# Down projections: order of the last units, place of the fourth weight sum and of the raw weights

## The chip, the cores and the metric

One core of a Trainium2 chip runs the whole kernel in one launch. The metric is the device time of one execution in microseconds. Engines: TensorE (PE) multiplies, VectorE (DVE) and ScalarE (ACT) work on tiles, GpSimd (POOL) here sets memory and issues DMAs, SyncE (SP) issues most DMAs.

## The reference

One decoder layer on 256 tokens of width 1024, in float32:

```python
h = h + 0.5 * swiglu(rmsnorm(h, ffn1_norm), ffn1_w_gu, ffn1_w_down)
h = h + hybrid_mixer(rmsnorm(h, mix_norm), w_in, ...)     # w_in: 1024 x 3088
h = h + 0.5 * swiglu(rmsnorm(h, ffn2_norm), ffn2_w_gu, ffn2_w_down)
h = h + sigmoid(rmsnorm(h, ple_norm) @ w_ple_gate) * (p @ w_ple_proj)
out = rmsnorm(h, final_norm)
# swiglu(x, w_gu, w_down): gate, up = split(x @ w_gu); (silu(gate) * up) @ w_down
```

The down projection is the last product of a SwiGLU: 256 x 2816 by 2816 x 1024. It stands twice, in FFN 0 and FFN 1.

## The kernel before, in words

**Units.** All weights pass through units of up to 4 chunks of 128 rows by 512 columns (1 MB), numbered 0 to 101 in the order in which TensorE uses them. For each unit SP loads the raw float32 weights into a ring of four places (`raw`), ScalarE copies them rounded to fp32r (`w_hi`, the high half, L1313), VectorE subtracts (`w_lo`, the low half, L1717), and TensorE does three matmuls per tile: high by high, high by low, low by high (L776). `w_hi` and `w_lo` have rings of four places too: the copy of unit v waits until TensorE is through with unit v - 4 (`unit_done`). Semaphores `hi_ready` and `lo_ready` count the halves in order of units, so ScalarE and VectorE take the units in TensorE's order; each engine's other work stands between them in an order written out by hand.

**The down projection.** The first 1024 of the 2816 rows are done by Strassen's method in Winograd's form: seven half products s0 to s6 of 4 chunks (12 matmuls each). Four quarters of the weights are loaded raw: 11 and 12 into places of the ring, 21 and 22 into buffers of their own (`raw_d`). Four of the products need sums of the quarters (`down_sum`, L1894, on VectorE, counted by `w_sums`); sum 3 leads to s5. The other rows are ordinary units n(column half, index): n00 to n03 and n10 to n13, 24 matmuls for two row tiles, 12 for the short n03 and n13. The order is `DOWN_ITEMS` (L79): n00 s0 n01 s1 n02 s2 n03 s3 s6 s4 n10 s5 n11 n12 n13. s4, s5 and the n1 units add to the same two banks of PSUM, which ScalarE sets from the banks of s0 and s3 (`down_seeded`).

**Behind s6.** VectorE adds the first half of the columns into the residual `h` (`more_resid`, L1899, four parts, and `resid`, L1725) and transposes it in blocks (`h_squares`, L1753); GpSimd writes it to DRAM and reads it back (`h_turn`, L695 and L698); ScalarE and VectorE make the halves of the transposed `h` from that (`h_part`, L1351 and L1789), which the next stage multiplies. When n13 is done, `last_rows` (L1777) does the same for the second half of the columns. The next stage is the input projection W_in behind FFN 0 (units 40 to 51, the first two on the first half of `h`, the next two on the second), and the PLE projection (units 96 and 97, two chunks each) and the gate (98 to 101) behind FFN 1. In FFN 0 VectorE and ScalarE also prepare constants of the mixer in the middle of the tail (L2036, L2040; L1474, L1476), and ScalarE takes the squares for the norm (L1324).

**SP** issues the loads in one order and waits ahead of each for the place it needs, `free(u)` being that the low half of unit u - 4 is made. In the tail it waits for n02's low half and loads n11, for n03's and loads n10, then for all four sums (`w_sums`), n12, n13, and the units of the next stage. Unit 6 of W_in waits on SP until the second half of `h` is back.

Of the kernel before, what the change touches and what calls it, by code (L numbers as in the profile page):

```python
# [32 lines left out]
N = 512  # L33
RING = 4
CH = 4
# [17 lines left out]
U_DOWN = [25, 81]  # L53
U_WIN = 40
# [22 lines left out]


DOWN_ITEMS = [("n", 0, 0), ("s", 0), ("n", 0, 1), ("s", 1), ("n", 0, 2), ("s", 2), ("n", 0, 3), ("s", 3), ("s", 6),  # L79
              ("s", 4), ("n", 1, 0), ("s", 5), ("n", 1, 1), ("n", 1, 2), ("n", 1, 3)]  # L80
DITEM = {item: d for d, item in enumerate(DOWN_ITEMS)}
LAST_ITEM = {b: ITEM["n", b, 1] for b in (2, 3, 4, 5, 8, 9, 10)} | {SIX: ITEM["s", 5], SEVEN: ITEM["s", 6]}

# [33 lines left out]
def chunks_of(u):  # L117

    for d in U_DOWN:
        if d <= u < d + 15:  # L120
            item = DOWN_ITEMS[u - d]
            return DOWN_CH[item[2]] if item[0] == "n" else CH
    return 2 if U_PROJ <= u < U_GATE else CH
# [3 lines left out]
D_UNITS = {U_DOWN[f] + DITEM["s", j]: (f, j) for f in range(2) for j in range(7)}  # L127


def loads_of(u):  # L130

    return sum(v not in S_UNITS and v not in D_UNITS for v in range(u % RING, u + 1, RING))


def h_backs(i):
# [79 lines left out]
def build(nc, x, p, ffn1_norm, ffn1_w_gu, ffn1_w_down, mix_norm, w_in, w_gk_up, b_gk, gla_out_norm,  # L215
# [6 lines left out]
    with ctx:  # L222
# [270 lines left out]
        def raw_of(u):  # L493

            if u in D_UNITS:
                f, j = D_UNITS[u]
                return down_quad(f, ("11", "11", "11", "12", "21", "22", "22")[j])
            if u in S_UNITS:
                f, j = S_UNITS[u]
                return quad(f, ("11", "11", "11", "12", "21", "11", "22")[j])  # L500
            return raw[:, u % RING, :chunks_of(u) * N]

        GU_W = [ffn1_w_gu, ffn2_w_gu]
        DOWN_W = [ffn1_w_down, ffn2_w_down]
# [3 lines left out]
        def _(sp):  # L508
# [20 lines left out]
            def unit(w, c0, col, u, wait=True):  # L529

                if wait:
                    free(u)
                nk = chunks_of(u)
                slot = u % RING
                wv = w.rearrange("(c p) f -> p c f", p=P)
                dst = raw[:, slot, :nk * N].rearrange("p (k f) -> p k f", k=nk)
                for a in range(2):
                    r = slice(a * nk // 2, (a + 1) * nk // 2)
                    sp.dma_start(dst[:, r, :], wv[:, c0 + r.start:c0 + r.stop, col:col + N]
                                 ).then_inc(raw_in[slot], 16)  # L540

            def ffn(f):
                U = U_GU[f]
                if f:
                    for q in range(4):
                        pair_unit(f, q)
                for kh in range(2):
                    gu_unit(f, 2, kh)
                if f:
                    i = H_TRIPS.index((2, 1))  # L550
                    sp.wait_ge(h_out, 16 * (i + 1))
                    for j in range(2, 4):
                        sp.dma_start(h_in[32 * j:32 * j + 32, :].rearrange("p (i e) -> p i e", i=4),
                                     bass.AP(tensor=h_dram.tensor, offset=2 * P * j, ap=[[2 * N, 32], [64 * N, 4], [1, 2 * P]])
                                     ).then_inc(h_back_sp, 16)
                    sp.wait_ge(h_back, h_backs(i))
                    sp.wait_ge(h_back_sp, 32)
                gu_unit(f, 3, 0)
                sp.wait_ge(lo_ready, U + 4)
                gu_quad(f, "11")  # L560
                gu_unit(f, 3, 1)
                sp.wait_ge(lo_ready, U + 6)
                gu_quad(f, "12")
                gu_unit(f, 4, 0)
                sp.wait_ge(sT_set, 2 * f + 1)
                gu_quad(f, "22")
                gu_unit(f, 4, 1)
                gu_quad(f, "21")
                for kh in range(2):
                    gu_unit(f, 5, kh)  # L570
                for b in range(8, NB):
                    for kh in range(2):
                        gu_unit(f, b, kh)

                D0 = U_DOWN[f]

                def down_n(n, i, wait=True):
                    unit(DOWN_W[f], KC + CH * i, n * N, D0 + DITEM["n", n, i], wait)

                def down_q(q):  # L580
                    w = DOWN_W[f].rearrange("(c p) f -> p c f", p=P)
                    c0, n = (0, KC // 2)[int(q[0]) - 1], 2 - int(q[1])
                    dst = down_quad(f, q).rearrange("p (k f) -> p k f", k=CH)
                    for a in range(2):
                        sp.dma_start(dst[:, 2 * a:2 * a + 2, :], w[:, c0 + 2 * a:c0 + 2 * a + 2, n * N:(n + 1) * N]
                                     ).then_inc(dquad_in[q], 16)

                down_n(0, 0)
                free(D0 + 1)
                down_q("11")  # L590
                down_n(0, 1)
                free(D0 + 3)
                down_q("12")
                down_n(0, 2)
                sp.wait_ge(unit_done, D0)
                down_q("22")
                down_n(0, 3)
                down_q("21")
                sp.wait_ge(lo_ready, D0 + DITEM["n", 0, 2] + 1)
                down_n(1, 1, False)  # L600
                sp.wait_ge(lo_ready, D0 + DITEM["n", 0, 3] + 1)
                down_n(1, 0, False)
                sp.wait_ge(w_sums, 8 * f + 8)
                down_n(1, 2)
                down_n(1, 3)

            xv = x.rearrange("(m p) d -> p m d", p=P)

# [31 lines left out]
            piece(6)  # L640
            pair_unit(0, 3)
            ffn(0)
            for i, (b, kh) in enumerate(WIN_UNITS):
                if i == 6:
                    sp.wait_ge(h_back, 128)
                if i == 10:
                    sp.wait_ge(nat_back, 128)
                unit(w_in, CH * kh, WIN_BLOCKS[b][1], U_WIN + i)
            for v, (n, kh) in enumerate([(0, 1), (1, 1), (0, 0), (1, 0)]):
                unit(w_out, CH * kh, n * N, U_WOUT + v)  # L650
            sp.wait_ge(pr_back, 64 * MH // 2)
            ffn(1)
            for n in range(2):
                unit(w_ple_proj, 0, n * N, U_PROJ + n)
            for i, (n, kh) in enumerate(GATE_UNITS):
                unit(w_ple_gate, CH * kh, n * N, U_GATE + i)

# [116 lines left out]
        def _(pe):  # L774
# [159 lines left out]
            def down_product(f, j):  # L934


                u = U_DOWN[f] + DITEM["s", j]
                slot = u % RING
                bank = [bank_a, bank_d, bank_b, bank_c, down_acc(f, 1, 0), down_acc(f, 1, 1), bank_b][j]

                def lhs(k):
                    if j in (0, 4, 5):
                        c, m = [(0, 0), (4, 0), (4, 1)][(0, 4, 5).index(j)]
                        return from_aT(c + k, m)
                    i, r = (1, 2, 3, 6).index(j), slice(k * P, (k + 1) * P)
                    return sT_hi[:, i, r], sT_lo[:, i, r]

                pe.wait_ge(lo_ready, u + 1)
                if j == 1:
                    pe.wait_ge(bank_set, 1)  # L950
                    pe.wait_ge(sT_lo_set, 2 * f + 2)
                if j == 2:
                    pe.wait_ge(down_seeded, 4 * f + 1)
                if j == 3:
                    pe.wait_ge(down_seeded, 4 * f + 2)
                if j == 4:
                    pe.wait_ge(down_seeded, 4 * f + 4)
                for k in range(CH):
                    l_hi, l_lo = lhs(k)
                    ins = exact3(bank, l_hi, l_lo, w_hi[:, slot, k * N:(k + 1) * N], w_lo[:, slot, k * N:(k + 1) * N],  # L960
                                 j < 2 and k == 0, j < 4 and k == CH - 1 or j == 6 and k == CH - 1)
                ins.then_inc(unit_done, 1)
# [53 lines left out]
            def ffn(f):  # L1016
# [10 lines left out]
                for d, item in enumerate(DOWN_ITEMS):  # L1027
# [6 lines left out]
                    if n == 0:  # L1034

                        pe.wait_ge(act_lo, NB * f + min(2 * i + 6, NB))
                    if n == 1 and i == 3:
                        pe.wait_ge(acc_read, 2 * B_DOWN[f] + 2)
                        last_down(u, B % 2)
                    else:  # L1040
                        unit(u, u % RING, B % 2, from_aT, KC + CH * i, DOWN_CH[i], n == 0 and i == 0, i == 3)
# [246 lines left out]
        def _(act_e):  # L1288
            A = nc.scalar.activation

            def split(v):
# [14 lines left out]
                    else:  # L1306
                        act_e.wait_ge(w_sums, 8 * f + (1, 2, 3, 5).index(j) + 1)
                else:
                    act_e.wait_ge(raw_in[slot], 32 * loads_of(v))
                if v >= RING:  # L1310
                    act_e.wait_ge(unit_done, v - (RING - 1))
                hi = pj_hi[:] if v == U_PROJ + 1 else w_hi[:, slot, :nk * N]
# [386 lines left out]
        def _(dve):  # L1699
# [213 lines left out]
            def ffn(f):  # L1913
# [92 lines left out]
                for d in range(13):  # L2006
# [8 lines left out]
                        act_squares(1, NB, p_nat)  # L2015
                    if d == 3:
                        part(10)
                    if d == 5:
                        down_sum(f, 3)
                    if d == 7:  # L2020
                        if f == 1:
                            act_part(1, NB, 0, pT_lo[:], pT_hi[:])
# [2 lines left out]
                        more_resid(f, 1, bank_d)  # L2025
                        dve.wait_ge(down_seeded, 4 * f + 4)
                        more_resid(f, 1, bank_c)
                        dve.wait_ge(unit_done, D0 + DITEM["s", 6] + 1)
                        more_resid(f, 0, bank_b)
                        resid(2 * f + 1, 0, 0.5)  # L2030
                        h_squares(f)
                    if f == 0 and d == 10:
                        for q in range(3):
                            dve.wait_ge(consts_hi, q + 1)
# [364 lines left out]
```

## Time and profile before

| | |
|---|---|
| median of 3 runs | 506.83 us (505.78 to 507.43) |
| profiled execution | 506.1 us, span 504.3 us |
| TensorE busy | 493.4 us, 98% of the span, 2418 matmuls |
| VectorE busy | 428.7 us, 85% |
| ScalarE busy | 313.9 us, 62% |
| GpSimd busy | 102.9 us, 20% |
| DMA | 120.33 MB, mean 239 GB/s |
| TensorE's mean granted clock | 0.997 |

A matmul of 512 columns shows 0.39 us in the records, though the next one starts 0.23 us later; so the idle time in brackets, counted from the end in the records, is somewhat less than the time between the starts would give. A bracket behind a row is the engine's idle time just before it and what ended it. The timeline merges rows of one kind ("x2"). q1 is the queue of SP's DMAs, q0 that of GpSimd's. FFN 0's down projection lies near 126 to 184 us, FFN 1's near 411 to 470.

### The profile page before, as it was taken

To read this page: it belongs to the slowest core of one execution; us is meant where nothing else is said; L and a number is where in the kernel's file an instruction comes from. 1 tells how busy PE (TensorE), PEld (TensorE's weight loads), DVE (VectorE), ACT (ScalarE), POOL (GpSimd) and SP (SyncE) were. 2 spreads that over 40 slices of the span, in tenths; PEclk is the share of its full clock that TensorE was granted. 3 is DMA by queue.
4 is the path that set the end of the run, shared out by engine and by line. 5 is a ranking of instruction groups with operands and counts; after the bars stand their busy time and mean duration, and the time that the engine had idled before them with its cause. 6 is when DMAs were issued, how large, how long until landed. Compare 5 with 4: busy or idle time off the path is not lost.

```text
span 504.3 us, 6585 instructions
## 1 busy us (share of the span) xinstructions
PE 493.4 (98%) x2418; PEld 401.4 (80%) x2418; DVE 428.7 (85%) x525; ACT 313.9 (62%) x391; POOL 102.9 (20%) x191
## 2 busy tenths in 40 slices
PE   8999999999999989999999999999999999999994
PEld 5888888888888778887787888888888888878873
DVE  4899998879999966788986779898977999996965
ACT  4885564664657466777774564638565545773747
POOL 1303222224310202130321010222222441202200
PEclk9999999999999999999999999999999999999998
DMA  8979667987785797849365948883698778449702
GB/s 264 378 252 384 207 209 240 282 290 251 253 259 173 224 366 228 338 130 360 98 217 194 317 146 283 277 266 108 196 332 275 264 236 283 132 156 281 293 22 83
DMA packets 77295, 120.33 MB, mean 239 GB/s; under 512 B 6190, under 2 KB 44760, under 8 KB 77136
## 3 DMA queue, kind: packets, MB, share of 16 engines
q1 hardware_dynamic: 67776, 93.34, 55.7%
q0 software_dynamic: 9184, 26.25, 15.3%
q8 instruction: 19, 0.31, 0.2%
q10 hardware_dynamic: 304, 0.33, 0.2%
q14 instruction: 12, 0.10, 0.1%
HBM read 107.56 MB, written 13.91 MB: 241 GB/s over the span
## 4 chain that ended last, share of the span: by engine, by line
PE 70%; DVE 16%; DMA 6%; issue 4%; ACT 1%; POOL 1%; SPq 0%; DVEq 0%; ACTq 0%
PE acc L776 58%; PE turn L776 7%; DVE w_lo L1717 6%; PE side L776 4%; DMA act_dram<-act_sq 2%; DVE raw L1894 2%; DMA act_in<-act_dram 1%; DVE h L1899 1%; DVE a_loT L1799 1%; DMA raw<-in_ffn_w_gu 1%; DVE raw_d L1894 1%; DMA h_dram<-h_sq 1%; DVE sT_lo L1863 1%; POOL act_in L684 1%; PE turn L816 1%
## 5 line engine op out<-in xcount | busy, mean ns | idle before, releaser
L1717 DVE TENSOR_TENSOR w_lo<-raw,w_hi 128x2048 fp32r<-128x2048 f32 (+1 forms) x88 | 194.7, 2224 | 26.3 <-ACT w_hi L1313 26.0
L1313 ACT ACTIVATE w_hi<-raw 128x2048 fp32r<-128x2048 f32 (+1 forms) x88 | 163.2, 1865 | 61.7 <-PE acc L776 31.5
L776 PE MATMUL acc<-w_hi,hT_hi 128*128 128x512 f32 x432 | 169.9, 394 | 1.7 <-issue 1.3
L776 PE MATMUL acc<-w_hi,hT_lo 128*128 128x512 f32 x432 | 168.2, 390 | 0.0
L776 PE MATMUL acc<-w_lo,hT_hi 128*128 128x512 f32 x432 | 168.1, 390 | 0.0
L776 PEld LDWEIGHTS acc<-w_hi,hT_hi 128*128 128x128 f32 x432 | 81.0, 188 | 21.4 <-issue 3.7
L776 PEld LDWEIGHTS acc<-w_hi,hT_lo 128*128 128x128 f32 x432 | 81.1, 188 | 17.1
L776 PEld LDWEIGHTS acc<-w_lo,hT_hi 128*128 128x128 f32 x432 | 81.1, 188 | 16.5 <-DVE w_lo L2249 0.4
L684 POOL DMA_DIRECT2D act_in<-act_dram x92 | 50.1, 551 | 107.0 <-DMA act_dram<-act_sq 84.1
L776 PE MATMUL acc<-w_hi,a_hiT 128*128 128x512 f32 x128 | 50.1, 391 | 1.5 <-DVE w_lo L1717 1.5
L776 PE MATMUL acc<-w_lo,a_hiT 128*128 128x512 f32 x128 | 49.9, 390 | 0.0
L776 PE MATMUL acc<-w_hi,a_loT 128*128 128x512 f32 x128 | 49.8, 389 | 0.0
L1376 ACT ACTIVATE silu_g<-acc,rstd 128x256 f32<-128x256 f32 x36 | 15.1, 472 | 48.8 <-PE acc L776 43.3
L679 POOL DMA_DIRECT2D act_dram<-act_sq x23 | 12.9, 563 | 86.4 <-DVE act_sq L1909 86.2
L776 PEld LDWEIGHTS acc<-w_hi,a_hiT 128*128 128x128 f32 x128 | 24.0, 188 | 7.3 <-DVE w_lo L1717 2.4
L776 PEld LDWEIGHTS acc<-w_hi,a_loT 128*128 128x128 f32 x128 | 24.0, 188 | 5.1
L776 PEld LDWEIGHTS acc<-w_lo,a_hiT 128*128 128x128 f32 x128 | 24.0, 188 | 4.9
L695 POOL DMA_DIRECT2D h_dram<-h_sq x5 | 2.8, 555 | 96.4 <-DVE h_sq L1753 96.4
L1827 DVE SCALAR_TENSOR_TENSOR act<-acc,rstd,silu_g 128x256 f32<-128x256 f32 x36 | 15.7, 480 | 3.4 <-ACT silu_g L1376 3.4
L1909 DVE STREAM_TRANSPOSE act_sq<-act 128x256 f32<-128x256 f32 x44 | 16.9, 424 | 0.9 <-DMA act_dram<-act_sq 0.6
L1359 ACT ACTIVATE a_hiT<-act_in 128x512 fp32r<-128x512 f32 x22 | 13.6, 619 | 3.7 <-DMA act_in<-act_dram 3.7
L776 PE MATMUL turn<-w_hi,sT_hi 128*128 128x512 f32 x40 | 15.6, 389 | 0.0
(276 smaller groups left out, 645.8 us busy)
## 6 DMA issues: line engine op xcount, KB each, us to landing
raw<-in_ffn_w_gu SPq DMA_DIRECT2D x74, 512.0 KB, 5.4
raw<-in_ffn_w_down SPq DMA_DIRECT2D x32, 512.0 KB, 4.9
raw<-in_w_in SPq DMA_DIRECT2D x24, 512.0 KB, 7.4
act_dram<-act_sq POOLq DMA_DIRECT2D x23, 256.0 KB, 4.9
act_in<-act_dram POOLq DMA_DIRECT2D x92, 64.0 KB, 3.9
raw_s<-in_ffn_w_gu SPq DMA_DIRECT2D x8, 512.0 KB, 7.8
raw_d<-in_ffn_w_down SPq DMA_DIRECT2D x8, 512.0 KB, 6.8
raw<-in_w_out SPq DMA_DIRECT2D x8, 512.0 KB, 5.3
```

Of the source, the lines that this page charges most:

```text
L679: pool.dma_start(act_dram[g % 2], act_sq[:]).then_inc(act_out, 16)
L684: pool.dma_start(act_in[32 * j:32 * j + 32, g % 2, :].rearrange("p (i e) -> p i e", i=4), bass.AP(tensor=act_dram.tensor, offset=g % 2 * P ...
L776: return nc.tensor.matmul(o, lhsT, rhs, start=start, stop=stop, skip_group_check=True)
L816: return nc.tensor.transpose(o, src, ident[:k, :k])
L1313: A(hi, raw_of(v), ACT.Copy).then_inc(hi_ready, 1)
L1359: A(dst.rearrange("p j (m i e) -> p (j m) i e", m=M, i=4), act_in[:, par, :].rearrange("p (i k e) -> p k i e", i=4, k=4), ACT.Copy).then_i ...
L1376: A(silu_g[:, m, :], gate_src(f, b, m)[:, 0:FB], ACT.Silu, scale=rstd[:, 2 * f, m:m + 1]).then_inc(silu_ready, 1)
L1717: V.tensor_tensor(lo, raw_of(v), hi.bitcast(F32), ALU.subtract).then_inc(lo_ready, 1)
L1799: V.tensor_tensor(lo.rearrange("p j (m i e) -> p (j m) i e", m=M, i=4), act_in[:, par, :].rearrange("p (i k e) -> p k i e", i=4, k=4), hi. ...
L1827: V.scalar_tensor_tensor(out=act[:, m, :], in0=gate_src(f, b, m)[:, FB:N], scalar=rstd[:, 2 * f, m:m + 1], in1=silu_g[:, m, :], op0=ALU.mu ...
L1894: V.tensor_tensor(out, a, b, ALU.subtract).then_inc(w_sums, 1)
L1909: ins = V.transpose(view(act_sq[:], [[P, 4], [64, 2], [1, 32]], 32 * m), view(src[:, m, :], [[32, 4], [P, 2], [1, 32]]))
```

## The change

TensorE's order of the tail becomes s3 s6 n10 n11 s4 s5 n12 n13. ScalarE and VectorE make the halves in that order. The wait for the set banks moves from s4 to n10. s6 goes to the first n0 bank instead of `bank_b`, so the residual reads `bank_b` without waiting for s6. On VectorE `down_sum(f, 3)` moves from its place behind s6's low half to behind `h_squares`. Raw weights: n10 goes to n02's place, n11 to n03's, n12 to that of quarter 12 (after s3's low half), n13 to n11's, the first unit of the next stage to that of quarter 11 (after all sums), the second to n10's. SP then waits for the low half of the first unit of the next stage before it goes on.

```diff
-DOWN_ITEMS = [..., ("n", 0, 3), ("s", 3), ("s", 6),
-              ("s", 4), ("n", 1, 0), ("s", 5), ("n", 1, 1), ("n", 1, 2), ("n", 1, 3)]
+DOWN_ITEMS = [..., ("n", 0, 3), ("s", 3), ("s", 6),
+              ("n", 1, 0), ("n", 1, 1), ("s", 4), ("s", 5), ("n", 1, 2), ("n", 1, 3)]
...
+RAW_SLOT = {U_DOWN[f] + d: (U_DOWN[f] + slot) % RING for f in range(2)
+            for d, slot in ((DITEM["n", 1, 0], 0), (DITEM["n", 1, 2], 3), (len(DOWN_ITEMS), 1))}
+def raw_slot(u):
+    return RAW_SLOT.get(u, u % RING)
 def loads_of(u):
-    return sum(v not in S_UNITS and v not in D_UNITS for v in range(u % RING, u + 1, RING))
+    return sum(v not in S_UNITS and v not in D_UNITS and raw_slot(v) == raw_slot(u) for v in range(u + 1))
...
+            def win_unit(i, wait=True):
+                b, kh = WIN_UNITS[i]
+                unit(w_in, CH * kh, WIN_BLOCKS[b][1], U_WIN + i, wait)
+            def first_next(f):
+                if f:
+                    unit(w_ple_proj, 0, 0, U_PROJ, False)
+                else:
+                    win_unit(0, False)
+            def second_next(f):
+                if f:
+                    unit(w_ple_proj, 0, N, U_PROJ + 1, False)
+                else:
+                    win_unit(1, False)
...
                 down_q("21")
                 sp.wait_ge(lo_ready, D0 + DITEM["n", 0, 2] + 1)
+                down_n(1, 0, False)
+                sp.wait_ge(lo_ready, D0 + DITEM["n", 0, 3] + 1)
                 down_n(1, 1, False)
-                sp.wait_ge(lo_ready, D0 + DITEM["n", 0, 3] + 1)
-                down_n(1, 0, False)
+                sp.wait_ge(lo_ready, D0 + DITEM["s", 3] + 1)
+                down_n(1, 2, False)
+                sp.wait_ge(lo_ready, D0 + DITEM["n", 1, 1] + 1)
+                down_n(1, 3, False)
                 sp.wait_ge(w_sums, 8 * f + 8)
-                down_n(1, 2)
-                down_n(1, 3)
+                first_next(f)
+                second_next(f)
+                sp.wait_ge(lo_ready, D0 + len(DOWN_ITEMS) + 1)
...
-            for i, (b, kh) in enumerate(WIN_UNITS):
+            for i in range(2, len(WIN_UNITS)):
...
-                unit(w_in, CH * kh, WIN_BLOCKS[b][1], U_WIN + i)
+                win_unit(i)
...
-            for n in range(2):
-                unit(w_ple_proj, 0, n * N, U_PROJ + n)
...
-                bank = [bank_a, bank_d, bank_b, bank_c, down_acc(f, 1, 0), down_acc(f, 1, 1), bank_b][j]
+                bank = [bank_a, bank_d, bank_b, bank_c, down_acc(f, 1, 0), down_acc(f, 1, 1),
+                        down_acc(f, 0, 0)][j]
...
-                if j == 4:
-                    pe.wait_ge(down_seeded, 4 * f + 4)
...
+                    if n == 1 and i == 0:
+                        pe.wait_ge(down_seeded, 4 * f + 4)
...
-                    if d == 5:
-                        down_sum(f, 3)
...
                         more_resid(f, 1, bank_c)
-                        dve.wait_ge(unit_done, D0 + DITEM["s", 6] + 1)
                         more_resid(f, 0, bank_b)
                         resid(2 * f + 1, 0, 0.5)
                         h_squares(f)
+                        down_sum(f, 3)
```

## Rows read from the trace of the kernel before

**Rows 1.** 140 to 168 us: length; busy PE, PEld, DVE, ACT, POOL; clock, DMA

```profile
140.00:168.00 28.00, 27.36 (x121) 22.34 (x121) 27.73 (x22) 20.62 (x22) 1.11 (x3) 1.00 0.61 207
```

**Rows 2.** timeline of TensorE, first FFN: start, duration, instruction, idle time before it

```profile
158.87 0.39 PE L776 MATMUL acc<-w_hi,a_hiT 128*128 128x512 f32 x1
...
167.83 0.50 PE L776 MATMUL acc<-w_hi,a_hiT 128*128 128x512 f32 x1 [0.64 <-DVE w_lo L1717]
...
185.76 0.47 PE L776 MATMUL acc<-w_hi,hT_hi 128*128 128x512 f32 x1 [1.28 <-issue]
...
197.72 0.45 PE L776 MATMUL acc<-w_hi,hT_hi 128*128 128x512 f32 x1
```

**Rows 3.** timeline of TensorE, second FFN and the gate behind it

```profile
453.46 0.50 PE L776 MATMUL acc<-w_hi,a_hiT 128*128 128x512 f32 x1 [0.87 <-DVE w_lo L1717]
...
482.53 0.50 PE L776 MATMUL acc<-w_hi,hT_hi 128*128 128x512 f32 x1 [0.15 <-DVE hT_lo L1789]
```

**Rows 4.** timeline of VectorE, end of the first FFN

```profile
157.87 2.29 DVE L1717 TENSOR_TENSOR w_lo<-raw,w_hi 128x2048 fp32r<-128x2048 f32 x1
...
165.52 2.25 DVE L1717 TENSOR_TENSOR w_lo<-raw_d,w_hi 128x2048 fp32r<-128x2048 f32 x1
167.69 4.48 DVE L1717 TENSOR_TENSOR w_lo<-raw,w_hi 128x2048 fp32r<-128x2048 f32 x2
172.09 0.69 DVE L2036 TENSOR_TENSOR lrw_pad<-lrw,lrw_pad 128x128 fp32r<-128x128 f32 x3
...
173.26 1.23 DVE L1717 TENSOR_TENSOR w_lo<-raw,w_hi 128x1024 fp32r<-128x1024 f32 x1
...
181.26 2.29 DVE L1717 TENSOR_TENSOR w_lo<-raw,w_hi 128x2048 fp32r<-128x2048 f32 x1 [4.30 <-ACT w_hi L1313]
183.48 2.18 DVE L1789 SCALAR_TENSOR_TENSOR hT_lo<-h_in,gains,hT_hi 128x128 fp32r<-128x128 f32 x8
```

**Rows 5.** timeline of ScalarE, end of the first FFN

```profile
155.05 1.92 ACT L1313 ACTIVATE w_hi<-raw 128x2048 fp32r<-128x2048 f32 x1 [1.74 <-DMA raw<-in_ffn_w_down]
...
161.48 0.69 ACT L1474 ACTIVATE lrw_pad<-lrw 128x128 fp32r<-128x128 f32 x3
...
164.29 0.63 ACT L1324 ACTIVATE junk<-h 128x512 bf16<-128x512 f32 x1 [1.82 <-DVE h L1725]
...
165.68 2.85 ACT L1313 ACTIVATE w_hi<-raw 128x2048 fp32r<-128x2048 f32 x2
172.72 1.92 ACT L1313 ACTIVATE w_hi<-raw 128x2048 fp32r<-128x2048 f32 x1 [4.19 <-DMA raw<-in_w_in]
...
196.39 1.71 ACT L1351 ACTIVATE hT_hi<-h_in,gains 128x256 fp32r<-128x256 f32 x4 [1.37 <-DMA h_in<-h_dram]
```

**Rows 6.** timeline of SP's DMA issues, at the start of two weight streams

```profile
167.80 0.89 SPq L539 DMA_DIRECT2D raw<-in_w_in  x2
...
457.84 3.44 SPq L539 DMA_DIRECT2D raw<-in_w_ple_gate  x5
```

**Rows 7.** GpSimd's DMA issues that read back from DRAM, and the wait before

```profile
137.31 2.17 POOL L684 DMA_DIRECT2D act_in<-act_dram  x4 [6.54 <-DMA act_dram<-act_sq]
...
191.78 2.18 POOL L698 DMA_DIRECT2D h_in<-h_dram  x4 [2.60 <-DMA h_dram<-h_sq]
...
476.64 2.22 POOL L698 DMA_DIRECT2D h_in<-h_dram  x4 [4.16 <-DMA h_dram<-h_sq]
```

**Rows 8.** DMA view, 178 to 185 us: packets, rate; issues, KB each, landing

```profile
DMA packets 1476, 2.85 MB, mean 407 GB/s; under 512 B 84, under 2 KB 84, under 8 KB 1476
...
raw<-in_w_in SPq DMA_DIRECT2D x2, 512.0 KB, 5.1
```

**Rows 9.** DMA queues (packets, MB), 130.20 to 137.31, then 471.93 to 476.64 us

```profile
q1 hardware_dynamic: 982, 1.86, 75.6%
...
q1 hardware_dynamic: 363, 0.68, 37.6%
q0 software_dynamic: 144, 0.52, 27.2%
```

More of the change, by code:

```diff
@@ L500, in raw_of @@
                 return quad(f, ("11", "11", "11", "12", "21", "11", "22")[j])
-            return raw[:, u % RING, :chunks_of(u) * N]
+            return raw[:, raw_slot(u), :chunks_of(u) * N]
         GU_W = [ffn1_w_gu, ffn2_w_gu]
@@ L533, in unit @@
                 nk = chunks_of(u)
-                slot = u % RING
+                slot = raw_slot(u)
                 wv = w.rearrange("(c p) f -> p c f", p=P)
@@ L1308, in split @@
                 else:
-                    act_e.wait_ge(raw_in[slot], 32 * loads_of(v))
+                    act_e.wait_ge(raw_in[raw_slot(v)], 32 * loads_of(v))
                 if v >= RING:
```

## The prediction

> **What bounds the kernel now.** I read the granted clock first: 1.00 in the stretch at issue, so no step below is a clock effect [rows 1]. Then the busy time of the engines in the tail of the first down projection (140 to 168 us): TensorE 27.36 of 28.00 us and VectorE 27.73 [rows 1]. TensorE carries the time, and VectorE, which makes the low half of each weight unit, has no reserve there. Then TensorE's timeline, for the places where it stops: 0.64 us ahead of s5 at 167.83, released by a low half, and 1.28 us ahead of the first W_in unit at 185.76 [rows 2]. The second is marked as issue, but VectorE's last h_part piece ends at 183.48 + 2.18 = 185.66 [rows 4], 0.1 us earlier, so that is what ended it. h_part was late because VectorE had waited 4.30 us for the high half of W_in unit 1 at 181.26 [rows 4]. In the second FFN the same places cost 0.87 us ahead of s5 and 0.15 us ahead of the gate's second half [rows 3]. So 2.9 us of stalls stand near the change. Last, what follows: after two W_in units (11 us) and eight small products TensorE starts unit 2 at 197.72 without an idle bracket [rows 2], and it needs h_part of the second half of h: ScalarE starts that at 196.39, ended by the return of h from DRAM [rows 5], 1.3 us ahead. That trip is thus as late as TensorE can bear already.
>
> **Order of products and the fourth sum, first FFN.** No matmul, half or sum is added or dropped; their places move. Product s6 goes to another bank at equal cost. Up to s6, which ends at 158.87 [rows 2], nothing changes. Then n10 and n11 run ahead of s4 and s5. From 167.83 to 184.48 (185.76 less the idle 1.28) there are 72 matmuls, 0.23 us each [rows 2], so a unit is 5.5 us, a half product or the short unit n13 2.75: n11 at 164.4, s4 at 169.9, s5 at 172.65, n12 at 175.4, n13 at 180.9, end 183.65.
>
> VectorE: a low half takes 2.2 us (two from 167.69 to 172.09 [rows 4]). n11's load now has the place of n10's, so its copy starts at 155.05 [rows 5] and its low half at 157.0; n10's started at 157.87 [rows 4]. From there to s5's at 165.52 lie the residual and the transposes, 7.65 us [rows 4]: the fourth sum starts at 164.65 and ends at 166.85. s4's low half ends at 169.05 (0.85 us of cover), s5's at 171.25 (1.4 us).
>
> The moved sum has a price on ScalarE: the copy of s5 waits there for 166.85, and behind it in order stand the constants, the squares and the copies of n12 and n13. From 161.48 to 165.68, less 1.82 idle, the constants and squares take 2.4 us [rows 5]. So s5's copy ends at 168.75, n12's copy runs from 171.15 to 173.05 and VectorE idles 1.8 us. n12's low half ends at 175.25 (0.15 us of cover). Constants on VectorE 1.17 (172.09 to 173.26 [rows 4]), n13 1.1, W_in units 0 and 1 4.4, h_part 2.18: n13 177.5, unit 0 179.7, unit 1 181.9, h_part 184.1. W_in starts at 184.2 rather than 185.76. **The stretch alone gains 1.5 us**; the 1.28 stall shrinks to 0.6.
>
> **Loads, and where the gain meets the next limit.** SP: n12 leaves earlier (at s3's low half), n13 about as before, W_in 0 and 1 right behind the sum, at 166.9 instead of 167.80 for the first [rows 6]. Their arrival is covered: the first 1 MB took from 167.80 [rows 6] to 172.72 [rows 5], and unit 0 is wanted at 173.9. Unit 1 is wanted at 177.9; before, its copy ended near 181.26 [rows 4] and so began near 179.3, but it left behind n11's low half at 169.9, and now 2 us earlier: 177.3, a thin cover (third rival). W_in 2 uses unit 0's place and waits, with 3 to 5 behind it on SP, for unit 0's low half: 179.75. Before, the loads were running through 178 to 185 at 407 GB/s, 2.85 MB [rows 8]. Now units 2 to 5 (eight loads of 512 KB [rows 8], 4.19 MB) all leave from 179.75. A unit needs 4.9 us from issue to use, 2.6 of them at 407 GB/s; of the other 2.3 I count 1.8 ahead of the data, so the stream runs from 181.6 on.
>
> h's second half goes out behind h_part: before at 191.78 - 2.60 - 0.56 = 188.62 [rows 7], now 1.5 earlier, at 187.1. By then 5.5 us x 0.407 = 2.25 MB have moved and 1.94 MB are queued, 4.8 us of DMA time. What a queue does to such a write: alone the 0.52 MB write takes 3.16 us from issue to the read back [rows 7]. In the gate it took 4.72 us (476.64 - 4.16 - 0.56 = 471.92 [rows 7]) while the loads moved 0.68 MB [rows 9], 1.67 us at 407 GB/s: 1.55 us more, 93% of it. The 0.26 MB write of 130.2 took 7.1 us [rows 7] while loads moved 1.86 MB [rows 9], 4.6 us: at least 3.9 more. Bounds for the hold here: 1.3 us (the write's 0.52 MB doubled by equal sharing) and 4.8 (all that is queued). I take 3.5, nearer the upper end, as both rows lie there, and below it, since any earlier stream or later write shortens the queue. The read back leaves at 187.1 + 3.16 + 3.5 = 193.8 rather than 191.78, 2.0 us late; it then has the DMA to itself, as before. h_part follows, and W_in unit 2 moves from 197.72 to 199.7. **First FFN: +2.0 us** (-0.2 to +3.3); TensorE waits some 3 us there. Behind it the kernel shifts as a whole.
>
> The Trainium skill (DMA: Bandwidth & Descriptors, Queues, rings and completion order) states that each DMA engine goes round-robin between the queues that have work, a packet at a time. The trace speaks against equal shares, by the 7.1 us above. By that rule this FFN would come out at -0.2 us instead of +2.0; it is the first rival below.
>
> **Second FFN.** The 0.87 us ahead of s5 [rows 3] go: VectorE has no constants to make, and n12 and n13 have over 1 us of cover. The FFN ends 0.9 us earlier. But the four gate units now wait for the low half of the first PLE unit, whose copy waits for s4's end: 452.6 (453.46 less the idle) + 5.5 for n11 = 458.1, then copy and the VectorE queue (n12, n13 ahead), about 461.6. Before they left at 457.84 [rows 6]. 4.19 MB from 463.3 at 407 GB/s; at 471.0, when h goes out, about 1.06 MB remain instead of 0.68, 2.6 us. With 2.3 us of hold the read back leaves at 476.5 against 476.64. **Second FFN: -0.1 us** (-1.0 to +0.3).
>
> **Sum.** The profiled execution took 506.1 (span 504.3 and 1.8 around it). 506.1 + 2.0 - 0.1 = 508.0. The median of the runs, 506.83, is 0.7 above it, so on its scale 508.8.
>
> **Rivals.** First, **equal sharing**: the writes are held 1.3 us only. First FFN -0.2; second: read back at 471.0 + 3.16 + 1.3 = 475.5, no longer late, so the full -0.9 and the 0.15. Sum -1.25, 505.6: not slower. For it: in the gate the write's 0.52 MB and the loads' 0.68 MB moved in the same 4.7 us [rows 9]. Against: the hold there was nearly the whole of the loads' time. It decides if the read back of h leaves by 191.8.
>
> Second, **no collision**: units 2 to 5 have left the queue when h goes out, as VectorE reaches unit 0's low half nearly 5 us earlier than I count (ScalarE's wait then holds up nothing). Both gains stand: -1.5 and -1.0, 504.3 on the scale of the medians. For it: VectorE's idle time of 1.8 us is my working, not a row. Against: it is not 5 us, the copy of s5 can't precede the sum, and the rest is queued in order.
>
> Third, **the stall only moves**: n12's low half, with 0.15 us of cover, or unit 1's load comes 1 us late, and W_in gains less than 1 us. The write then goes out 1 us later into a queue 1 us shorter: the first FFN still ends at about +1.5 to +2, 508.5. It changes the path, hardly the sum.
>
> **How the numbers follow.** About 0.3% (1.5 us) is what can be told from no change. Forecast with the third rival: 0.58; 0.06 of it falls within 0.3%, holds under 3 us. Equal sharing: 0.27, of which 0.07 is faster by more. No collision: 0.15, 0.13 faster. So faster 0.20, same 0.28, slower 0.52. The range runs from 505.0 (beyond the value of equal sharing, and short of no collision) to 510.2 (the upper bounds of the hold, +3.3 and +0.3 on 506.83, less their rare meeting).
>
> **What would show it.** Right: s5 and n11 without an idle bracket; W_in's start near 184; a DMA gap around 175 to 180 and loads at full rate until about 192; the read back of h near 194; an idle bracket of some 3 us on TensorE ahead of W_in unit 2, released by h_part; in the gate the read back near 476.5. Wrong: a read back at or before 191.8, W_in unit 2 before 197.7, or an idle bracket elsewhere in the tail, ahead of n10 or s4, which would make VectorE's order the cause.

## The result and the profile after

The changed kernel takes 514.77 us (median of 4 runs, 513.86 to 516.91), the kernel before 506.3 in the runs beside it: a ratio of 1.0171, interval 1.0133 to 1.0210. It is slower, as forecast, but by some 8 us instead of 2. The profiled execution took 513.86 us, the shortest of the four; its span is 512.1 against 504.3: 7.8 us to account for.

The page of the kernel after: span, busy time of the engines, and TensorE's costliest group with the idle time ahead of it.

```profile
span 512.1 us, 6583 instructions
...
PE 494.6 (97%) x2418; PEld 401.9 (78%) x2418; DVE 429.1 (84%) x525; ACT 314.1 (61%) x391; POOL 102.9 (20%) x191
...
L807 PE MATMUL acc<-w_hi,hT_hi 128*128 128x512 f32 x432 | 170.6, 395 | 7.9 <-DVE hT_lo L1821 7.1
```

The number of matmuls is unchanged, and 7.1 us of waits for the low half of the transposed h (h_part, now L1821) are new (before, 0.15). TensorE's timeline of the kernel after, in the two tails (n10, n12, start of W_in, W_in unit 2, second half of the gate), shows where they stand; [rows 2, 3] are the same places before.

```profile
159.91 0.50 PE L807 MATMUL acc<-w_hi,a_hiT 128*128 128x512 f32 x1 [1.43 <-ACT acc L1499]
...
177.25 0.50 PE L807 MATMUL acc<-w_hi,a_hiT 128*128 128x512 f32 x1 [0.42 <-DVE w_lo L1749]
...
186.11 0.47 PE L807 MATMUL acc<-w_hi,hT_hi 128*128 128x512 f32 x1 [0.37 <-issue]
...
202.26 0.79 PE L807 MATMUL acc<-w_hi,hT_hi 128*128 128x512 f32 x1 [4.06 <-DVE hT_lo L1821]
...
490.32 0.50 PE L807 MATMUL acc<-w_hi,hT_hi 128*128 128x512 f32 x1 [3.03 <-DVE hT_lo L1821]
```

W_in unit 2 starts at 202.26 instead of 197.72, **4.54 us late**. GpSimd's timeline after (L726 writes h, L729 reads it back; L775 and L777 are the two steps of a small bias row) answers to [rows 7]:

```profile
139.95 0.53 POOL L775 DMA_DIRECT2D bias_row_dram<-bias_row  x1
145.22 0.57 POOL L777 DMA_DIRECT2D bias_skew_dram<-bias_row_dram  x1 [4.75 <-DMA bias_row_dram<-bias_row]
...
188.98 0.56 POOL L726 DMA_DIRECT2D h_dram<-h_sq  x1 [16.66 <-DVE h_sq L1785]
196.41 2.18 POOL L729 DMA_DIRECT2D h_in<-h_dram  x4 [6.88 <-DMA h_dram<-h_sq]
...
476.84 0.56 POOL L726 DMA_DIRECT2D h_dram<-h_sq  x1 [13.69 <-DVE h_sq L1785]
483.89 2.22 POOL L729 DMA_DIRECT2D h_in<-h_dram  x4 [6.49 <-DMA h_dram<-h_sq]
```

From the issue of h's write to the read back it is 196.41 - 188.98 = 7.43 us, against 3.16 before. I call what the trip takes beyond these 3.16 us the hold: here 4.27 us. In the gate the trip is 7.05, a hold of 3.89, against 1.56 before. SP's issues show why loads were in the way: both streams leave a few us ahead of the write (before [rows 6], the first pair left at 167.80 and the rest one place at a time; the gate's at 457.84).

```profile
181.74 4.22 SPq L548 DMA_DIRECT2D raw<-in_w_in  x8
...
468.38 4.24 SPq L548 DMA_DIRECT2D raw<-in_w_ple_gate  x8
```

The DMA queues of the kernel after while the write was under way, 188.98 to 196.41 and then 476.84 to 483.89 (packets, MB, share), beside [rows 9]:

```profile
q1 hardware_dynamic: 1050, 2.02, 77.4%
q0 software_dynamic: 144, 0.52, 17.3%
...
q1 hardware_dynamic: 974, 1.86, 68.3%
```

The first trip in two parts, 188.98 to 192.8 and 192.8 to 196.41, shows where the hold sits:

```profile
q1 hardware_dynamic: 692, 1.35, 103.8%
...
q1 hardware_dynamic: 358, 0.67, 49.5%
q0 software_dynamic: 144, 0.52, 35.5%
```

No packet of the write (q0) ran until 193.2, 4.2 us behind the issue; then its 144 ran within some 2.6 us, among those of the loads (q1). Before, the first ran 1.1 us behind the issue, and the 144 took some 1.4 us. From the last packet to the read back it is some 0.6 us in both. So about 3 us of the hold lie ahead of the write's first packet and about 1.2 in its data, and nothing to speak of behind it.

Behind the wait of 4.06 us the clock was low. Windows of the kernel after (length; busy PE, PEld, DVE, ACT, POOL; granted clock as a share of 2.4 GHz; DMA):

```profile
202.00:204.00 2.00, 1.74 (x4) 1.45 (x5) 2.00 (x8) 1.97 (x4) 0.00 (x0) 0.52 1.01 335
204.00:206.00 2.00, 2.00 (x7) 1.52 (x7) 1.99 (x1) 2.00 (x2) 0.57 (x1) 0.63 0.99 362
206.00:208.00 2.00, 2.00 (x11) 1.62 (x10) 1.97 (x1) 0.00 (x0) 0.00 (x0) 1.00 1.06 399
```

From the first matmul of unit 2 to the small products behind it, it is 209.37 - 202.26 = 7.11 us, before 203.25 - 197.72 = 5.53: **1.6 us** lost at a granted clock of 0.52 and 0.63 (near the lower of its two levels, 1.2 GHz, for much of the stretch). Up to here the shift is 4.54 + 1.6 = 6.1. The gate's second half starts at 490.32 against 482.53, 7.8 late, so the second FFN adds **1.7**. Sum: 4.54 + 1.6 + 1.7 = 7.8, the whole difference.

Why W_in itself started at 186.11 and not earlier: n11's copy on ScalarE was late, and with it the setting of n10's and n11's banks and VectorE's work up to h_part, which ends at 183.82 + 2.19 = 186.01. ScalarE's timeline of the kernel after, beside [rows 5]:

```profile
156.98 1.92 ACT L1345 ACTIVATE w_hi<-raw 128x2048 fp32r<-128x2048 f32 x1 [4.22 <-DMA raw<-in_ffn_w_down]
...
159.32 0.54 ACT L1499 ACTIVATE acc<-side 128x512 f32<-128x512 f32 x1
...
168.87 1.92 ACT L1345 ACTIVATE w_hi<-raw_d 128x2048 fp32r<-128x2048 f32 x1 [7.17 <-DVE raw_d L1926]
...
200.98 1.70 ACT L1383 ACTIVATE hT_hi<-h_in,gains 128x256 fp32r<-128x256 f32 x4 [5.02 <-DMA h_in<-h_dram]
```

n11's copy began at 156.98, forecast 155.05, since its load came late; the banks of n10 and n11 are set behind it (159.32), and TensorE waits 1.43 us for that. The bias row went with it. GpSimd's write of it went out at 139.95, behind a load of weights at 139.51, and took until 145.22; before it went out at 139.47, ahead of the load at 140.04:

```profile
139.47 0.53 POOL L744 DMA_DIRECT2D bias_row_dram<-bias_row  x1
141.58 0.57 POOL L746 DMA_DIRECT2D bias_skew_dram<-bias_row_dram  x1 [1.57 <-DMA bias_row_dram<-bias_row]
```

The second step spreads the row over 1.5 MB. It left 3.6 us later than before and was under way when n11's load was issued, at 147.85. In four of the 14 profiled executions the second step left later than 145 us (the change, e1, e2, e7), and these four alone have the wait for the set banks, 1.43 to 2.64 us. That the spread slowed the load is argued from this, not shown.

### The profile page after: what moved, and what is told of

The parts are those of the page before. It is cut to its first block, busy times and chain, and to the rows that moved or that the text cites. A ratio compares the mean times of both kernels' runs of the same rounds, so it can differ in the third digit from the quotient of the medians.

```text
span 512.1 us, 6583 instructions
## 1 busy us (share of the span) xinstructions
PE 494.6 (97%) x2418; PEld 401.9 (78%) x2418; DVE 429.1 (84%) x525; ACT 314.1 (61%) x391; POOL 102.9 (20%) x191
## 4 chain that ended last, share of the span: by engine, by line
PE 78%; DVE 10%; DMA 6%; issue 3%; ACT 2%; POOL 1%; SPq 0%; DVEq 0%; ACTq 0%
PE acc L807 64%; PE turn L807 8%; PE side L807 5%; DVE w_lo L1749 3%; DMA h_dram<-h_sq 3%; DMA raw<-in_ffn_w_down 2%; DVE raw L1926 1%; DMA h_in<-h_dram 1%; PE turn L847 1%; ACT w_hi L1345 1%; DVE h_sq L1785 1%; DVE hT_lo L1821 1%; POOL h_in L729 1%; DVE h L1931 1%; DVE a_loT L1831 0%
## 5 line engine op out<-in xcount | busy, mean ns | idle before, releaser
L726 POOL DMA_DIRECT2D h_dram<-h_sq x5 | 2.8, 555 | 92.0 <-DVE h_sq L1785 92.0
L1345 ACT ACTIVATE w_hi<-raw_d 128x2048 fp32r<-128x2048 f32 x6 | 11.5, 1916 | 15.2 <-DVE raw_d L1926 13.7
L1821 DVE SCALAR_TENSOR_TENSOR hT_lo<-h_in,gains,hT_hi 128x128 fp32r<-128x128 f32 x40 | 10.9, 346 | 10.2 <-ACT hT_hi L1383 10.2
```

What stands on the lines that cost most here:

```text
L1345: A(hi, raw_of(v), ACT.Copy).then_inc(hi_ready, 1)
L1821: V.scalar_tensor_tensor(out=hT_lo[:, k, c].rearrange("p (i e) -> p i e", i=4), in0=view(h_in[:], [[2 * P, 4], [1, 32]], 64 * (k - 4 * n) ...
```

## The experiments

Theory: units 2 to 5 of the next stage leave together when unit 0's low half is made, the write of h is held by what is then queued on SP's queue, and TensorE waits for h_part. Rivals: equal sharing of the queues; the order of the products or the moved sum by itself. Each ratio is to the kernel before.

**How the hold depends on what is queued.** SP already waits ahead of W_in unit 6 until the second half of h is back. On the changed kernel that wait moves ahead of unit 4 (e1) or unit 5 (e2), so that only two or three units stand in the stream with the write:

```diff
-                if i == 6:
+                if i == 4:        # e1;  e2: if i == 5:
                     sp.wait_ge(h_back, 128)
```

> The changed kernel, with W_in units 4 and 5 loaded only when the second half of h is back (as unit 6 is), so that units 2 and 3 alone (2.1 MB) are queued when GpSimd's write of h is issued. Theory 'held by the queue': the write waits for what SP has queued ahead of it; 2.1 MB are nearly through by then, so from the write's issue to the read back it takes under 4 us instead of 7.43, W_in unit 2 starts near 198 instead of 202.3, TensorE has no long wait and no fall of the granted clock, and the time is about 509 (514.8 in the changed kernel). Rival 'shared equally': the write is slowed by 1.3 us at most, the 7.43 us are something else, and the time stays near 514. Rival 'order of the engines' (the late copy of n11 and the moved sum cost the time): stays near 514.

> The same with W_in unit 5 alone held back: 3.15 MB queued. Held by the queue: about 0.9 MB are left when the write is issued, it takes 3.2 + about 2.2 = 5.4 us, W_in unit 2 starts near 200; the clock may be spared as TensorE waits only 2 us; time 510.5 to 512, between the two others. Shared equally: as with four units, near 514. Order of the engines: near 514.

GpSimd's timeline in e1:

```profile
190.32 0.56 POOL L726 DMA_DIRECT2D h_dram<-h_sq  x1 [16.66 <-DVE h_sq L1785]
194.15 2.18 POOL L729 DMA_DIRECT2D h_in<-h_dram  x4 [3.27 <-DMA h_dram<-h_sq]
```

and in e2:

```profile
190.31 0.56 POOL L726 DMA_DIRECT2D h_dram<-h_sq  x1 [16.66 <-DVE h_sq L1785]
195.25 2.18 POOL L729 DMA_DIRECT2D h_in<-h_dram  x4 [4.39 <-DMA h_dram<-h_sq]
```

The holds are 3.83 - 3.16 = 0.67 us with two units in the stream, 1.78 with three, 4.27 with four. The times are no better, and miss what was expected: e1 520.86 us (519.58 to 524.19), ratio 1.0296 [1.0248, 1.0345]; e2 515.48, 1.0173 [1.0139, 1.0207]. In e1 the fault is the experiment's own: on ScalarE the copy of unit 4 stands ahead of h_part, and its load now waited for h:

```profile
206.66 1.91 ACT L1345 ACTIVATE w_hi<-raw 128x2048 fp32r<-128x2048 f32 x1 [11.19 <-DMA raw<-in_w_in]
```

TensorE then waited 10.18 us ahead of unit 2. In e2 it waited 2.29 us there, and the clock stayed at 1.00 from 200 to 210, but 1.42 us came back at 211.57, where TensorE waited for VectorE's work behind the late low half of a W_in unit, and behind the gate's wait of 3.61 us the clock fell to 0.66 (490 to 495). Both profiled runs also have a longer wait ahead of n10 than the change's, 2.64 and 2.60 us. So the hold is shown to follow the queue; that its removal gives the time back is not shown by these two.

**The same in the gate.** On the changed kernel the last gate unit leaves when the write of h has landed:

```diff
             for i, (n, kh) in enumerate(GATE_UNITS):
+                if i == 3:
+                    sp.wait_ge(h_out, 80)
                 unit(w_ple_gate, CH * kh, n * N, U_GATE + i)
```

> The changed kernel with the last gate unit's load held back on SP until the last write of h has landed, so that about 1 MB less is queued when h goes out in the second FFN. Theory (the write is held by what is queued in front of it): hold near 2 us there instead of 3.9, the gate's second half about 2 us earlier, the wait ahead of it 1 us instead of 3.0, time 512.8 to 513.5. Rival (equal sharing between the two queues): the hold stays near 3.9 or goes down by less than 0.5, time 514.5; or the read back now shares the queues with the late load and nothing is gained.

516.34 us (515.21 to 519.58), 1.0198 [1.0156, 1.0241]: a miss in time. The trip fell from 7.05 to 478.83 - 474.54 = 4.29 us, a hold of 1.13, but ScalarE has the last unit's copy ahead of h_part here too, and TensorE waited 5.04 us:

```profile
485.42 1.91 ACT L1347 ACTIVATE w_hi<-raw 128x2048 fp32r<-128x2048 f32 x1 [5.58 <-DMA raw<-in_w_ple_gate]
```

**One late wait in the kernel before.** If the release of the loads is the cause, a wait on SP alone must make the loss with the old order and the old sum:

```diff
             for i, ... in enumerate(WIN_UNITS):
+                if i == 2:
+                    sp.wait_ge(lo_ready, U_WIN + 2)
```

> The kernel before, with one wait added on SP: W_in units 2 to 5 leave only when the low half of W_in unit 1 is made (183.5), as their late start in the changed kernel, with the old order of products and sums. Held by the queue: about 2.8 MB are queued when h goes out at 188.6, the write takes 3.2 + 4 to 6 us, W_in unit 2 starts at 202 to 204, the clock falls, time 511 to 515. Rival 'the order of products and sums costs the time': near 506.3, as the order is the old one. Rival 'shared equally': unit 2 at 199, 507.6.

514.47 us (513.21 to 515.17), 1.0135 [1.0089, 1.0181]. GpSimd's timeline in this run:

```profile
190.73 0.56 POOL L697 DMA_DIRECT2D h_dram<-h_sq  x1 [17.53 <-DVE h_sq L1755]
198.54 1.64 POOL L700 DMA_DIRECT2D h_in<-h_dram  x3 [7.25 <-DMA h_dram<-h_sq]
```

A hold of 4.65 us; unit 2 started at 204.77 behind a wait of 4.80. This one wait, in the first FFN alone, makes nearly the whole loss without the new order. It is a stronger dose: it waits for unit 1's low half, and the loads left at 185.69, 5.0 us ahead of the write, against 7.2 in the change. The profiled run also had the wait for the set banks, 1.74 us, here ahead of s4, so that stall needs no new order either.

**The sum back in its old place, and the bias row early.** e3 is the change with `down_sum(f, 3)` where it was; e6 the change with GpSimd's bias row written earlier; e8 both; e9 the kernel before with the early row.

```diff
                     if d == 5:                    # e3, e8: on VectorE
+                        down_sum(f, 3)
...
                         h_squares(f)
-                        down_sum(f, 3)
...
             for b in range(NB):                   # e6, e8, e9: on GpSimd
+                if b == 9:
+                    pool.wait_ge(bias_set, ...)
+                    pool.dma_start(row_dram, bias_row[:]).then_inc(row_out, 16)
                 act_turn(b)
-            pool.wait_ge(bias_set, ...)
-            pool.dma_start(row_dram, bias_row[:]).then_inc(row_out, 16)
```

> The changed kernel with the fourth weight sum back in its old place behind s6's low half, all else as changed. Held by the queue: ScalarE no longer stands behind the sum, the low half of W_in unit 0 and with it the load of units 2 to 5 come 2 to 4 us earlier, so less is queued when h goes out: write to read back 4.5 to 6 us, in the gate likewise; time 508 to 511. Order of the engines in the other form (the sum has to be behind the residual, or the residual comes late): h's first half goes out 2.2 us later and the time does not fall, 514 to 516.

> The changed kernel with GpSimd's 12 KB write of the bias row issued one block earlier (ahead of the transposes of block 9), so that it can't fall behind n10's load; the 1.5 MB spread of the row then leaves near 140 instead of 145. Theory 'the late n11 is a race of two DMAs': n11's copy starts near 155 as in the kernel before, the 1.43 us stall ahead of n10 goes, W_in starts at 184.2 as forecast, W_in unit 2 near 200.4, and the time is 510 to 513 with less spread than 513.9 to 516.9. Rival 'third rival of the prediction' (a later write meets a shorter queue, so the stall hardly counts): W_in starts at 184.2, but unit 2 still near 202, time about 514.5. Rival 'n12's load at s3 slows n11's': n11 stays at 157, nothing changes.

> The changed kernel with the fourth sum back in its old place and the bias row's write early. Theory: with the sum back the spread of 505.7 to 511.1 was the race of the bias row; without it the runs stay near 505.5 to 506.5, at or a little under the kernel before. Rival: the spread is the clock's, and stays.

> The kernel before with the bias row's write early alone. If the race is in the kernel before too (its runs go from 505.5 to 508.8), the upper values go: median 505.5 to 506. If the spread is something else: unchanged, 506.3.

e3: 507.09 us, 1.0019 [0.9994, 1.0045]; e8: 506.84, 1.0000 [0.9977, 1.0022]; e6: 514.65, 1.0168 [1.0122, 1.0214]; e9: 506.54, 0.9991 [0.9971, 1.0010]. e3 came out under its 508 to 511, e6 above its 510 to 513. The sum in its old place takes the loss away. It does not take the hold away: SP's stream and GpSimd's trip in e3 are

```profile
176.62 4.12 SPq L548 DMA_DIRECT2D raw<-in_w_in  x8
...
184.94 0.56 POOL L726 DMA_DIRECT2D h_dram<-h_sq  x1 [10.57 <-DVE h_sq L1785]
191.47 2.18 POOL L729 DMA_DIRECT2D h_in<-h_dram  x4 [5.97 <-DMA h_dram<-h_sq]
```

a hold of 3.37 us, but the write and the read back come 4 to 5 us earlier than in the change, so that unit 2 starts at 198.11, near the 197.72 of before. The early row removed the stall ahead of n10 in the profiled run of e6 (511.09 us), yet its median equals the change's; the late row is not what the median's loss consists of.

**The clock.** Fourteen matmuls whose result nothing uses stand ahead of unit 2, in the changed kernel (e4) and in e6's (e12), to keep TensorE at work through the wait:

```diff
                     elif i == 2:
+                        if k == 0:
+                            pe.wait_ge(lo_ready, u + 1)
+                            for _ in range(14):
+                                mm(turn[:, 0, :], hT_hi[:, 0, 0:P], w_hi[:, u % RING, 0:N], True, True)
                         h_back_in(1, 1, k)
```

> The changed kernel with 14 matmuls of W_in unit 2's weights into a free bank (results unused) while TensorE waits for h ahead of unit 2; 3.2 us of work inside the wait of 4.1. Theory 'the clock fell because TensorE stood still': granted clock stays at 1.00 from 197 to 210, unit 2's 24 matmuls take 5.5 us instead of 7.3, unit 2 starts when it did, time about 1.5 to 2 us less: 513. Rival (the slow 24 matmuls wait for something else, as halves or h): unit 2 still takes 7.3 us, time unchanged at 514.8.

> The changed kernel with the bias row early and 14 matmuls, whose result nothing uses, ahead of W_in unit 2, which fill about 3.2 us of TensorE's wait. Theory (the clock's fall behind that wait costs about 1.5 us by itself): granted clock 1.00 through 195 to 205, the profiled run near 509.5, the median about 1.5 below that with the row early alone (514.65), that is near 513. Rival (only the wait counts, the clock's fall is made up for later because TensorE waits again for the next trip): median within 0.7 of 514.65.

e4: 514.46 us (509.81 to 516.27), 1.0149 [1.0095, 1.0203]; e12: 513.58 (513.02 to 514.5), 1.0128 [1.0090, 1.0166]. In both the clock is 1.00 behind unit 2's wait; e4's window:

```profile
200.00:205.00 5.00, 4.56 (x20) 3.75 (x21) 4.95 (x10) 4.15 (x6) 0.57 (x1) 1.00 1.00 361
```

In e12 it then fell behind the gate's wait of 3.50 us, which is left as it was:

```profile
485.00:490.00 5.00, 1.90 (x5) 1.51 (x6) 2.56 (x9) 3.15 (x6) 0.00 (x0) 0.75 0.01 2
490.00:495.00 5.00, 5.00 (x15) 3.90 (x14) 1.83 (x1) 0.04 (x1) 0.00 (x0) 0.57 0.00 0
```

e12's median is 1.1 us below e6's, within the intervals; so the fall after a wait is shown by the rows, and its price of 1.6 us in the one stretch, but not a gain in time from filling the wait: e4's expected 513 was missed.

**Other places in the ring.** The order and the sum stay as in the change, with e6's row; W_in unit 2 takes n12's place and unit 4 that of unit 0, in the gate likewise, so that SP waits ahead of units 2 to 5 for the low halves of n12, n13, unit 0 and unit 1, one by one, instead of for unit 0's ahead of all. e11 is that with the sum back.

```diff
 RAW_SLOT = {... for d, slot in (..., (len(DOWN_ITEMS), 1),
+                (len(DOWN_ITEMS) + 2, 3), (len(DOWN_ITEMS) + 4, 1))}
...
-                sp.wait_ge(lo_ready, D0 + len(DOWN_ITEMS) + 1)
...
                 if i == 6:
                     sp.wait_ge(h_back, 128)
+                    sp.wait_ge(lo_ready, U_WIN + 5)
```

> The changed kernel with GpSimd's bias row early and two places of the ring changed: W_in unit 2 takes n12's place instead of unit 0's, and unit 4 unit 0's, so that SP waits for n12's low half (near 175) instead of unit 0's (near 180) ahead of units 2 to 5; in the second FFN the gate's units likewise. Order of the products and place of the fourth sum stay as in the change. Theory (the late start of the next stage's loads holds the write of h and makes the loss): units 2 to 5 leave near 175, 177.5, 180 and 182, little is queued when h goes out near 186, the write is held under 2 us instead of 4.3, W_in unit 2 starts before 198, no idle bracket over 1 us ahead of it, no fall of the clock; in the second FFN the gates leave near 456 to 462 and the second half of the gate waits under 0.5. Time 504.0 to 506.5, ratio to the kernel before 0.995 to 1.000. Rival (the order of the products or the moved sum costs by itself, through ScalarE and VectorE): stays at 510 or more.

> As the run with the two places changed, and the fourth weight sum back at its old place on VectorE. Theory: W_in starts near 182.5 as in the run with the sum back, and now units 2 to 5 leave with n12's low half, 4 to 5 us ahead of unit 0's; the write of h goes out near 185, is held under 2.5 us, and unit 2 starts near 195 to 196.5. Time 502.5 to 505.0, ratio 0.992 to 0.998, the fastest of the versions. Rival (the place doesn't matter once the sum is back, because VectorE or ScalarE is the bound behind the trip): same as with the sum back alone, 506.8.

| | sum in its old place | sum behind h_squares |
|---|---|---|
| unit 2 in unit 0's place | e8: 506.84, 1.0000 [0.9977, 1.0022] | e6: 514.65, 1.0168 [1.0122, 1.0214] |
| unit 2 in n12's place | e11: 503.61, 0.9946 [0.9920, 0.9972] | e10: 505.61, 0.9958 [0.9930, 0.9985] |

SP and GpSimd in e10:

```profile
173.27 7.60 SPq L549 DMA_DIRECT2D raw<-in_w_in  x8
...
185.02 0.56 POOL L727 DMA_DIRECT2D h_dram<-h_sq  x1 [16.65 <-DVE h_sq L1787]
188.34 2.18 POOL L730 DMA_DIRECT2D h_in<-h_dram  x4 [2.75 <-DMA h_dram<-h_sq]
```

The loads leave from 173.27 to 180.87, the write is held 0.16 us, TensorE has no idle bracket between 150 and 200 in this run, and unit 2 starts at 194.51, 3.2 us earlier than before. The gate's trip is still 5.83 us there (1.31 MB in the way) and costs 1.32 us. With these places, the changed kernel is a little faster than the one before. The moved sum costs 7.8 us in the upper row; in the lower one the two intervals overlap. (The profiled spans of the upper row, 505.3 and 509.3, are only 4.0 apart; what the other runs lose beyond that is in no trace.) The place alone costs 3.2 us, e8 against e11. The loss against the kernel before needs both, the late sum and the place. e11, 503.61 us, is the fastest version, and beats both kernels.

## Why the prediction was right or wrong

The forecast was +2.0 us in the first FFN and -0.1 in the second; the profiled execution shows +6.1 and +1.7. The 5.9 us between are a late start and a hold of the first FFN that were put too low (2.5 together), a fall of the clock that had no term (1.6), and a queue in the second FFN that was put too short (1.8).

**Place and mechanism of the wait: right.** The write of h is held by the next stage's loads, its return is late, and TensorE waits for h_part ahead of W_in unit 2. e10 against e6 shows that with the late sum it is the place, and by it the loads' late release, that makes the loss; e7 shows that a late release alone can make one nearly as large.

**W_in's start: working right, one input wrong.** The forecast was 184.2 and a write at 187.1. Where the bias row went out ahead of the load, it came so: in e4's profiled run W_in started at 184.18 and the write at 187.04. In the change's own profiled run n11's load was 1.9 us later, and with it W_in (186.11) and the write (188.98). The moved sum's price on ScalarE was worked out rightly, too (s5's copy waits 7.17 us for it), only 2 us later than forecast (168.87 instead of 166.85), for the same reason. I took n11's load time from n10's row without asking what else is issued beside it. The wait of 1.43 us ahead of n10 is one of the signs of being wrong that I had named; but it was not VectorE's order that made it, it was ScalarE's setting of the banks, which stands behind n11's copy and had no term in the sum.

**The late write and the queue: wrong.** Under the third rival I let a later write meet a shorter queue, and so put the delay at next to nothing. n12 did wait (0.42 us) and the write was late. The loads are released by unit 0's low half, on the same chain, and so move with it: 181.74 instead of 179.75. From release to write it was 7.24 us against 7.35 forecast; the queue was no shorter, and the delay went into the sum in full, 1.9 us.

**Hold in the first FFN: mis-sized.** Forecast 3.5 us (bounds 1.3 to 4.8), measured 4.27; the runs with the same queue gave 4.48 (e6) and 4.35 (e4). Together with the late start: 2.0 + 1.9 + 0.8 = 4.7, measured 4.54.

**The clock: a missing term.** I read 1.00 in the tail and concluded that no step was a clock effect, though I forecast a wait of some 3 us. It was 4.06, and the clock behind it cost 1.6 us. The Trainium skill (TensorE: Matmul & The Clock Gate, Part 1: The HAM clock gate) states that the array's clock is gated to half when the engine has been idle, and released by activity; the trace agrees behind this wait, with 0.52 over 2 us, while behind the gate's wait of 3.03 us it shows 1.00.

**Second FFN: the queue was mis-sized.** The FFN's own gain came: with the shift of 6.1 taken off, the write went out at 470.7, forecast 471.0, and the gate's loads left at 462.3, forecast 461.6. But 1.86 MB moved in front of the write's end instead of the 1.06 I counted, so the hold was 3.89 instead of 2.3, and +1.7 stands for the -0.1. Two things made it. From the loads' issue to the write it was 8.46 us instead of the 9.4 forecast. And in that time they moved 2.33 MB, where 407 GB/s from 1.8 us behind the issue would have made 2.7: the first packet ran about 1 us behind the issue, but the rate was lower, 259 GB/s from 473 to 475.

**Equal sharing: it falls.** The rule of round-robin between queues, which the prediction takes from the Trainium skill (DMA: Bandwidth & Descriptors, Queues, rings and completion order), would by the prediction's estimate bound the hold by 1.3 us. While both queues moved data the trace is not far from it: 0.52 MB of q0 and 0.59 of q1 from 193.0 to 195.8. But about 3 us of the hold lie ahead of the write's first packet. The holds, measured against the data that SP's queue moved during the trip, are 0.16 us at 0.32 MB (e10), 1.78 at 0.97 (e2), 2.67 at 1.31 (e10's gate), 3.37 at 1.62 (e3), 4.27 at 2.02, 4.65 at 2.41 (e7). From 0.97 MB up that is about 2 us per MB, nearly the time of the loads themselves at 407 GB/s (2.46 us per MB); below, it scatters from 0.5 to 3 (e5's gate 1.13 us at 0.77 MB, e7's 2.15 at 0.71). A longer trip also lets more loads pass, so the row of numbers alone would prove little; but e1, e2, e5 and e10 set the queue, and the hold followed. Why the first packet waits is not shown. Nor is e1's 0.67 us explained, with nothing on SP's queue in that stretch: its first packet ran 1.1 us behind the issue, as before, but its 144 took some 1.9 us.

**No collision** came true only with other places: its 504.3 is near e10's 505.61 and e11's 503.61. **The range** ended at 510.2 since I took the upper bounds of the two FFNs, +3.3 and +0.3, as rarely met together. Both were passed (+6.1 and +1.7): the start and the clock had no room in the first, and the second hold, 3.89 us, was longer than the 2.6 that I counted as queued.

Not settled: how much of the spread of the change's runs (513.86 to 516.91) is the bias row's race and how much the clock. The runs with a lower mean clock are longer (0.994 at 513.86, 0.985 at 516.91). In e6, where the row is early in every run, the spread is as wide, from 511.09 at 0.994 to 516.44 at 0.985; so a spread like this needs no late row.

## What to carry to other kernels

When a buffer's next user waits in an in-order queue, ask which event frees it and when the transfers behind that wait will run: a place that came free 5.5 us later (the loads left from 178.81 on in e6, from 173.27 on in e10) put 2 MB of loads in front of a 0.5 MB write on another queue, and the write was late by nearly the loads' own time. A load that is held back must not feed work that stands, on its engine, ahead of what the write is for (e1, e5). And two edits can cost far more together than each alone: in the table the place costs 3.2 us and the sum 2.0 (not clear of noise), both 11.0. Vary both before one is blamed.

## What the runs showed of the hardware

A write of 0.52 MB on GpSimd's queue ran its first packet 1.1 us behind its issue when SP's queue was nearly empty, and 3.8 to 4.2 us behind it in the trips during which SP's queue moved 1.62 to 2.41 MB (both of the change, e3, e7). The bias row's write of 12 KB on GpSimd's queue took 145.22 - 139.95 = 5.27 us when it was issued 0.44 us behind a 1 MB load on SP's queue, and 2.11 when it was issued 0.57 ahead of it. After TensorE had waited 4.06 us the granted clock was 0.52 and 0.63 over the next 4 us; after the gate's wait of 3.03 us, in the same execution, the windows from 490 to 496 show 1.00, but after 3.50 us in e12 0.75 and 0.57. After 3.14 us in e3 the window from 198 to 200 shows 0.50; after 3.48 us at e1's gate the windows from 498 to 505 show 1.00. So a wait of 3.0 to 3.5 us was followed by a fall in some places and by none in others; its length alone did not decide.
